# Opening LayerNorm of a two-block transformer kernel: squares around an early mean, and GpSimd taking more of the work

**Trace summary.** One profiled execution on the slowest core, in us unless ns is written; L12 is line 12 of the kernel. 1 busy time (PEld: TensorE's weight loads), 2 busy tenths in 40 slices (PEclk: granted clock), 3 DMA queues, 4 the chain that ended last, 5 costly groups with the idle time before them and its releaser, 6 DMA issues.

```text
span 3368.5 us, 48408 instructions
## 1 busy us (share of the span) xinstructions
PE 3289.0 (98%) x19118; PEld 2642.8 (78%) x19118; DVE 1785.0 (53%) x2417; ACT 1381.8 (41%) x2162; POOL 1298.7 (39%) x798
## 2 busy tenths in 40 slices
PE   7999999999999999999999999999999999999998
PEld 5877787677778878888787878888886887888886
DVE  7333325545346769777784352033364256555677
ACT  5333324344324464333443355233323363444544
POOL 2322115535322756545425654211122665444102
PEclk9999999999999999999999999999999999999999
DMA  4221213222325423333563333212333432445664
GB/s 120 79 64 58 70 58 110 71 95 70 128 89 209 140 79 106 101 94 104 192 199 94 94 119 119 67 57 85 112 122 108 132 94 66 137 142 194 225 194 141
DMA packets 404639, 381.99 MB, mean 113 GB/s; under 512 B 18464, under 2 KB 322464, under 8 KB 401600
## 3 DMA queue, kind: packets, MB, share of 16 engines
q1 hardware_dynamic: 373952, 332.77, 31.7%
q10 hardware_dynamic: 30464, 46.14, 4.0%
HBM read 291.91 MB, written 86.93 MB: 112 GB/s over the span
## 4 chain that ended last, share of the span: by engine, by line
PE 46%; DVE 3%; ACT 1%; issue 1%; POOL 0%; DMA 0%; DVEq 0%; ACTq 0%
PE psum L2046 20%; PE psum L4641 10%; PE psum L2684 7%; PE psum L1664 5%; PE psum L1711 1%; PE psum L2720 1%; PE psum L1701 0%; DVE conv L3056 0%; DVE acc L4677 0%; DVE w_lo L2579 0%; PE psum L1682 0%; PE psum L1684 0%; ACT w_hi L1978 0%; PE psum L4119 0%; DVE w_raw L4592 0%
## 5 line engine op out<-in xcount | busy, mean ns | idle before, releaser
L1997 POOL TENSOR_TENSOR w_lo<-w_raw,w_hi 128x1024 fp32r<-128x1024 f32 (+1 forms) x239 | 573.6, 2400 | 1120.6 <-ACT w_hi L1978 1100.9
L1978 ACT ACTIVATE w_hi<-w_raw 128x1024 fp32r<-128x1024 f32 (+1 forms) x243 | 251.3, 1035 | 452.3 <-PE psum L2046 429.6
L281 PE MATMUL psum<-x_hi,w_hi 128*128 128x512 f32 x832 | 361.0, 434 | 8.2 <-ACT gate L325 4.3
L2046 PE MATMUL psum<-x_hi,w_hi 128*128 128x512 f32 x912 | 342.2, 395 | 5.1 <-DVE acc L4677 2.6
L2046 PE MATMUL psum<-x_hi,w_lo 128*128 128x512 f32 x912 | 337.5, 390 | 0.0
L2046 PE MATMUL psum<-x_lo,w_hi 128*128 128x512 f32 x912 | 337.5, 390 | 0.0
L281 PE MATMUL psum<-x_hi,w_lo 128*128 128x512 f32 x832 | 328.0, 394 | 0.0
L281 PE MATMUL psum<-x_lo,w_hi 128*128 128x512 f32 x832 | 327.3, 393 | 0.0
L2046 PEld LDWEIGHTS psum<-x_hi,w_hi 128*128 128x128 f32 x912 | 171.2, 188 | 45.8 <-issue 6.4
L281 PEld LDWEIGHTS psum<-x_hi,w_hi 128*128 128x128 f32 x832 | 157.2, 189 | 56.3 <-issue 20.0
L2046 PEld LDWEIGHTS psum<-x_lo,w_hi 128*128 128x128 f32 x912 | 171.7, 188 | 37.1 <-issue 1.9
(11 more groups left out here) (812 smaller groups left out, 7775.1 us busy)
## 6 DMA issues: line engine op xcount, KB each, us to landing
w_raw<-in_w_in SPq DMA_DIRECT2D x105, 512.0 KB, 4.5
merge_raw<-gates ACTq DMA_DIRECT2D x48, 512.0 KB, 4.3
x_raw<-mlp_forms SPq DMA_DIRECT2D x76, 256.0 KB, 3.3
gates<-gate SPq DMA_DIRECT2D x32, 512.0 KB, 2.9
w_raw<-in_w_mlp_out SPq DMA_DIRECT2D x54, 256.0 KB, 3.0
mlp_forms<-mlp_staged SPq DMA_DIRECT2D x13, 1024.0 KB, 3.9
w_raw<-in_w_ffn_up SPq DMA_DIRECT2D x24, 512.0 KB, 3.9
ffn_x_raw<-ffn_forms SPq DMA_DIRECT2D x46, 256.0 KB, 3.9
```

Source lines behind the costliest of these rows:

```text
L281: last = pe.matmul(bank, w[:, k, :], x[:, k, half(h)], start=(k == 0 and j == 0), stop=(k == KT - 1 and j == 2))
L1978: act.activation(self.view(self.c.wh, i), self.view(self.c.wr, i), ACT.Copy).then_inc(self.sig["w_hi"], 1)
L1997: pool.tensor_tensor(self.view(self.c.wl, i), self.view(self.c.wr, i), self.view(self.c.wh, i).bitcast(F32), ALU.subtract).then_inc(self.s ...
L2046: last = pe.matmul(self.bank(t, h)[0:m, :], w[:, k, col:col + m], x(k)[:, 512 * h:512 * h + 512], start=(k == 0 and n == 0), stop=(k == nk ...
```

**Old kernel.**

| what | before |
|---|---|
| median of 3 runs (lowest to highest) | 3373.0 us (3372.93 to 3374.75) |
| profiled execution: span | 3368.5 us |
| TensorE (PE) busy | 3289.0 us, 98% of the span |
| VectorE (DVE) busy | 1785.0 us, 53% |
| ScalarE (ACT) busy | 1381.8 us, 41% |
| GpSimd (POOL) busy | 1298.7 us, 39% |
| granted TensorE clock, 0 to 10, 10 to 20, 20 to 30, 30 to 40, 40 to 50 us | 1.00, 0.80, 0.67, 0.85, 1.00 of full |
| TensorE busy in the same five stretches | 3.81, 6.61, 3.41, 9.79, 8.99 us of 10 |

**Reference program.**

```python
def layer_norm(x, w, b):
    x32 = x.astype(jnp.float32)
    mu = jnp.mean(x32, -1, keepdims=True)
    var = jnp.mean(jnp.square(x32 - mu), -1, keepdims=True)
    return ((x32 - mu) * lax.rsqrt(var + LN_EPS) * w + b).astype(x.dtype)
...
    x = layer_norm(x, ln_in_w, ln_in_b)
    for i in range(DEPTH):
        z = x @ w_in[i]
        z_ret, z_rwkv, z_gla, z_hgrn, z_gate = split_cols(z, GROUP_COLS)
```

**Modification.** The first half's mean is no longer taken ahead of the squares. VectorE adds the first two tiles of x (the pair p = 0), TensorE averages that sum alone ("shift", which times 4 stands for the whole mean), VectorE subtracts it from each tile into x_sq, and ScalarE squares that; the full mean is summed beside it, and the variance is the mean square minus the square of (mean - 4 shift). The centring of x itself comes later, four tiles by VectorE and four by GpSimd. GpSimd also takes three of the four pair sums of x, two of the four pair sums of the squares, the weight remainders of strips 0, 1 and 7, and the seven additions of the second half's sum. TensorE runs products of the ones with themselves, whose results nobody reads, ahead of, between and behind the sums. For the second half, the mean's sum moves from behind strip (0, 1) to behind (0, 2), and the variance's from behind (0, 3) to behind (0, 5); the order of the copies and additions on ScalarE and VectorE is changed to fit.

```diff
         def _(pe):
             pe.wait_ge(sig["ones"], 16)
-            norm.tensor_mean_by_pair(pe)
-            norm.tensor_var_by_pair(pe)
+            norm.tensor_sums(pe, core.ps[:, 7, 0:P])
...
-                if (h, j) == (0, 1):
+                if (h, j) == (0, 2):
                     norm.tensor_mean(pe, 1)
-                if (h, j) == (0, 3):
+                if (h, j) == (0, 5):
                     norm.tensor_var(pe, 1)
...
         def _(act):
...
-            norm.square(act, 0)
+            norm.square_spread(act)
+            norm.keep_mean(act)
             st.hi(act)
-            norm.deviation(act, 0)
+            norm.deviation_spread(act)
...
-            mixes(2)
-            norm.square(act, 1)
-            mixes(1)
-            mixes(1)
+            mixes(3)
+            norm.square(act, 1, range(6))
+            mixes(1)
+            norm.square(act, 1, range(6, KT))
+            mixes(2)
             norm.deviation(act, 1)
-            mixes(1)
             for kt in range(KT):
                 norm.hi(act, 1, kt)
-                if kt in (3, 4):
+                if kt in (1, 5):
                     mixes(1)
-            mixes(2 * KT - 7)
+            mixes(2 * KT - 8)
...
         def _(dve):
             dve.memset(eps[:, :], 1e-5).then_inc(sig["eps"], 1)
-            norm.add_pairs(dve)
-            norm.centre(dve, 0)
+            norm.add_pair(dve, 0, "pair_first")
+            norm.spread(dve)
+            for p in (2, 3):
+                norm.add_square_pair(dve, p, "sq_pair_late")
+            norm.offset(dve)
+            norm.centre_first(dve, 0, "centred_own")
+            norm.spread_out(dve)
+            norm.centre_first(dve, 1, "centred_own")
             dve.wait_ge(sig["consts"], 48)
-            dve.tensor_scalar(om[:, :], mu[:, :], -1.0, 1.0, ALU.mult, ALU.add).then_inc(sig["one_mu"], 1)
-            norm.add(dve, 1)
-            st.lo_of(dve, 0)
-            st.lo_of(dve, 1)
...
                 for kt in range(KT):
+                    if h == 0 and kt < 2:
+                        dve.wait_ge(sig["centred_own"], kt + 1)
+                    elif h == 0 and kt < 4:
+                        norm.centre_first(dve, kt, "centred_own")
+                        dve.wait_ge(sig["centred_own"], kt + 1)
+                    elif h == 0:
+                        dve.wait_ge(sig["centred_pool"], kt - 3)
                     norm.scale(dve, h, kt)
                     if kt:
                         norm.lo(dve, h, kt - 1)
                     if kt in between:
                         shifts(1)
-                    if h and kt == 3:
-                        st.lo_of(dve, 7)
                 norm.lo(dve, h, KT - 1)
             scales(0, ())
+            dve.tensor_scalar(om[:, :], mu[:, :], -1.0, 1.0, ALU.mult, ALU.add).then_inc(sig["one_mu"], 1)
             st.lo_of(dve, 2)
+            shifts(3)
             norm.centre(dve, 1)
-            shifts(2)
             norm.add_squares(dve, 1)
-            shifts(2)
-            scales(1, (3, 7))
-            shifts(2 * KT - 6)
+            shifts(3)
+            scales(1, (2, 6))
+            shifts(2 * KT - 8)
...
         def _(pool):
-            norm.add_square_pairs(pool)
+            norm.add_pair(pool, 1, "pair")
+            norm.add_pair(pool, 2, "pair")
+            norm.add_square_pair(pool, 0, "sq_pair")
+            norm.add_pair(pool, 3, "pair")
+            norm.add_square_pair(pool, 1, "sq_pair")
+            st.lo(pool, n=2)
+            st.taken(pool, norm.tm[0])
+            for kt in range(4, KT):
+                norm.centre_first(pool, kt, "centred_pool")
+            norm.add(pool, 1)
             for h, j in strips:
                 st.lo(pool, tiles[h, j][0])
```

More of the change, by code:

```diff
@@ L3184, in add, with pair @@
                               ).then_inc(self.sig["x_added"], 1)
[L3186 to L3194, removed]
-        t = self.tm[0]
[L3196 to L3200, removed]
+    def pair(self, p):
+        return self.sq[:, p, half(1)]
@@ new lines, in add_pair @@
+    def add_pair(self, eng, p, signal):
+        for k in (2 * p, 2 * p + 1):
+            eng.wait_ge(self.sig[f"x0{k}"], 16)
[5 more added lines that the diff above has]
+        dve.wait_ge(self.sig["shift"], 1)
+        for k in range(KT):
+            dve.wait_ge(self.sig[f"x0{k}"], 16)
+            dve.scalar_tensor_tensor(out=self.sq[:, k, half(0)], in0=self.shift(), scalar=-4.0, in1=self.raw[:, k, half(0)],
+                                     op0=ALU.mult, op1=ALU.add).then_inc(self.sig["off"], 1)
@@ new lines, in square_spread @@
+    def square_spread(self, act):
+        for k in range(KT):
+            act.wait_ge(self.sig["off"], k + 1)
+            act.activation(self.sq[:, k, half(0)], self.sq[:, k, half(0)], ACT.Square).then_inc(self.sig["sq"], 1)
+    def add_square_pair(self, eng, p, signal):
+        eng.wait_ge(self.sig["sq"], 2 * p + 2)
+        x = self.sq[:, 2 * p, half(0)]
+        eng.tensor_tensor(x, x, self.sq[:, 2 * p + 1, half(0)], ALU.add).then_inc(self.sig[signal], 1)
+    def keep_mean(self, act):
+        t = self.tm[0]
+        self.st.done(act, t)
+        self.st.out(act.activation(self.total[:, half(0)], self.st.bank(t), ACT.Copy), t)
@@ new lines, in offset @@
+    def offset(self, dve):
[7 more added lines that the diff above has]
+        t, d = self.tv[0], self.rstd[:, half(0)]
+        self.st.done(dve, t)
+        dve.wait_ge(self.sig["offset"], 2)
+        self.st.out(dve.tensor_tensor(d, self.st.bank(t), d, ALU.subtract), t)
@@ new lines, in deviation_spread @@
+    def deviation_spread(self, act):
+        r = self.rstd[:, half(0)]
+        self.st.taken(act, self.tv[0])
+        act.activation(r, r, ACT.Ln, bias=self.eps[:, 0:1]).then_inc(self.sig["log"], 1)
+        act.wait_ge(self.sig["log"], 1)
+        act.activation(r, r, ACT.Exp, scale=-0.5).then_inc(self.sig["rstd"], 1)
+    def centre_first(self, eng, k, signal):
+        x = self.raw[:, k, half(0)]
+        eng.tensor_tensor(x, x, self.total[:, half(0)], ALU.subtract).then_inc(self.sig[signal], 1)
@@ new lines, in tensor_sums, with idle, sum_, squares @@
+    def tensor_sums(self, pe, warm):
+        sig, mean, var = self.sig, self.tm[0], self.tv[0]
+        def idle(n):
+            for _ in range(n):
+                pe.matmul(warm, self.ones, self.ones, start=True, stop=True)
+        def sum_(t, x, first, last):
+            ins = pe.matmul(self.st.bank(t), self.ones, x, start=first, stop=last)
+            if last:
+                ins.then_inc(sig["mm"], 1)
+        def squares(p):
+            sum_(var, self.sq[:, 2 * p, half(0)], p == 0, p == KT // 2 - 1)
+        idle(8)
[20 more added lines that the diff above has]
+        idle(16)
@@ L3220, in centre, with square @@
                 self.st.out(ins, t)
-    def square(self, act, h):
-        for k in range(KT):
+    def square(self, act, h, ks):
+        for k in ks:
             if k < KT - 1:
-                act.wait_ge(self.sig["centred"], (KT - 1) * h + k + 1)
+                act.wait_ge(self.sig["centred"], k + 1)
             else:
                 self.st.taken(act, self.tm[h])
-            act.activation(self.sq[:, k, half(h)] if k or not h else self.partial(), self.raw[:, k, half(h)], ACT.Square
+            act.activation(self.sq[:, k, half(h)] if k else self.partial(), self.raw[:, k, half(h)], ACT.Square
                            ).then_inc(self.sig["sq"], 1)
[L3231 to L3244, removed]
     def partial(self):
@@ L3318, in first_products @@
         def first_products(pe, h):
[L3320 to L3323, removed]
             for kt in range(KT):
@@ L3327, in first_products @@
                     t, i = tiles[h, j]
+                    if kt == 0:
+                        st.start(pe, t)
+                        pe.wait_ge(sig["w_lo"], i + 1)
                     wh, wl = st.cube(core.wh, i), st.cube(core.wl, i)
```

**Outcome.** About level: a run takes 0.3% more time than it did.

The changed kernel takes 3386.02 us (median of 6 runs, 3382.05 to 3388.22) against 3375.51 us for the kernel before in the same comparison (6 runs, 3372.93 to 3376.64). The ratio is 1.003, with a 95% interval of 1.002 to 1.0041: about 10.5 us slower. The profiled execution took 3384.95 us, with a span of 3383.2 us; the profile of before has a span of 3368.5 us. That pair differs by 14.7 us and not by 10.5; the kernel before alone spreads over some 10 us from run to run (3370.91 to 3380.65 in the 27 runs that stand beside the first experiments), so the traces are used for where time goes and the medians for how much.

The account below looks back on a forecast made before the run. TensorE (98% busy) was taken to bound nearly the whole kernel, so opening losses stay. First products 5 us later plus 4 us second-half wait made about 8 to 9 us slower: 3381 us, between 3368 and 3389.

Parts of the forecast that it names:

- Turns of VectorE and GpSimd: Opening: VectorE and GpSimd take turns on SBUF operands; some 11 to 13 meetings of about 1 us cost 11 to 13.
- The gain of the early squares: Opening: centrings and full mean leave the chain; undisturbed, rstd near 20.5 us, first product near 23, about 7 us gained.
- First products about 5 us later: Opening: 11 to 13 us of turns on VectorE's chain make the first products end about 5 us later, not 7 earlier.
- Second half about 4 us: After the second half's later variance sum: some 20 us of work, about 16 covered by TensorE's strips, about 4 more waiting.

Follow-up runs that it names:

- the first experiments: Changed kernel with GpSimd's additions late (3381.7 us), second half's variance sum a strip earlier (3388.16), both edits (3379.76), or reciprocal deviation in PSUM (3380.26); before: 3373.83.
- the six edited kernels: Changed kernel with additions late, variance earlier, both, rstd in PSUM, second half as before, or that plus rstd in PSUM: 3381.7, 3388.16, 3379.76, 3380.26, 3380.92, 3375.51 us.

**Why the prediction was right, and where its sizes were off.**

The kernel became slower for two causes of about equal size. GpSimd was given work on SBUF operands during the stretch in which VectorE feeds the first products, and the two engines then hold each other up. And the second half's norm was put into a later order, in which its last x_lo comes too late for strip (1, 0). In the traces the first cost 6.9 us (strip (0, 2) starts at 51.45 us instead of 44.57), the second 6.8 us (46.87 instead of 40.06 us from there to the copy of strip (1, 0)). With the second half's order alone put back, the second cost was gone (40.10 us); which part of that order made it, the place of the two sums, the copies between them or the weight remainder given to GpSimd, was not separated. With the second half's order put back and the scalings' second operand moved to PSUM, the kernel took 3375.51 us against 3375.16 us for the kernel before, a ratio of 1.0002 (0.9993 to 1.0011).

The prediction was 3381 us, 8 to 9 us slower by its sum; measured were 3386.02 us, 10.5 us slower. Both of its terms were too small: about 5 and 4 us were forecast, and the traces show 6.9 and 6.8, together 13.7. That the sum came nearer to the measured difference than the terms to theirs is luck, as this pair of traces lies further apart than the medians. Point by point:

- **Turns of VectorE and GpSimd: right.** It said that a VectorE and a GpSimd operation that meet on SBUF operands take turns, and counted 11 to 13 such meetings of about 1 us. In the changed kernel 12 VectorE operations from 17 us on are drawn out, by 14.1 us in all: nine of 1.65 to 1.76 us instead of 0.68 to 0.75 (together 9.1 us), one in a pair of scalings (1.3 us), and two centrings ahead of rstd, 2.83 and 2.24 us instead of 0.68 (3.7 us). Two additions of squares before them (2.58 us together) are not counted. That they are turns on SBUF operands, and not another slowness, was shown twice: with GpSimd's seven additions held back until the last x_lo, the same operations took 0.68 to 0.75 us and strip (0, 2) started at 44.23 us; with only the scalings' second operand in PSUM, and GpSimd as busy as ever, the scalings took 0.75 us and the centrings beside them still 1.78.
- **The gain of the early squares: right that it exists, not measured in full.** The mean and the centring leave the chain ahead of rstd; that was put at 7 us undisturbed, with rstd near 20.5 us and the first product at 23. In the trace of the changed kernel rstd was ready at 23.38 us (26.07 before) and the first product came at 27.93 (30.21 before): 2.7 and 2.3 us earlier. Two centrings beside GpSimd's weight remainders, 2.83 and 2.24 us long, stand ahead of and behind the correction of the variance, at 17.25 and 20.61 us. This trace is one of the faster ones: in the six edited kernels, which do the same up to there, rstd is ready at 22.92 us once and at 24.89 to 25.51 us five times, where another VectorE operation ahead of it meets a weight remainder and lasts 2.88 us, where it took 0.69 in the changed kernel. No run took GpSimd out of that part, so the 7 us stay an estimate. In the nearest run, with the additions held back, the last product of the first two strips started only 0.6 us sooner than in the kernel before (41.73 against 42.31).
- **First products about 5 us later: mis-sized, 6.9 us.** This is the turns' 11 to 13 us less the gain of 7. The loop of scalings and x_lo starts 4.2 us earlier (23.49 against 27.71) and lasts 11.5 us longer (22.7 against 11.2 us, 1.4 of it for the two centrings that moved into it).
- **Second half about 4 us: the term that was most off, 6.8 us.** The step was that some 20 us of work follow the variance sum, and that TensorE has about 16 us of products to cover them. The cover was sized rightly: two strips of 5.45 us and seven eighths of a third are 15.7 us. The work took 22.0 us. The prediction took 5.7 us off the 25.7 us of the kernel before for one weight remainder that left VectorE's loop, but in that kernel's trace it lasts 1.23 us and VectorE waits 0.86 us ahead of it. Two scalings of 2.39 and 2.56 us beside weight remainders on GpSimd stay in the loop; the kernel before has two such operations too (2.38 and 2.53 us). TensorE then finished strip (1, 0) after a wait of 2.96 us, with its matmuls about 0.43 us apart at first instead of 0.227.
- **What the runs corrected in the theory:** the place of the variance sum alone is not the lever it was taken for. Moved one strip earlier, it won 1.6 us of the 5 expected, since the loop behind it grew from 22.0 to 26.1 us as a third VectorE operation met a weight remainder. The whole former order, both sums with the copies between them, won 6.8 us.

On the turns the Trainium skill has a rule, in "SBUF — State Buffer", section "Who interferes with whom": a VectorE instruction with two SBUF inputs contends with a GpSimd instruction that reads SBUF, and one with at most one SBUF input, outside the two-port modes, does not. The traces agree: 1.65 to 1.76 us with both operands in SBUF, 0.75 us for the same scaling with one of them in PSUM.

**What to carry to other kernels.**

Before work is moved from VectorE to GpSimd, look at what VectorE does in the same microseconds: where its operations read two SBUF operands, each GpSimd operation of 1.28 us drew one of 0.74 us out to about 1.7, so handing over seven additions off the critical path lengthened the critical path by as many turns: held back, they let the last x_lo end 7.4 us sooner. Either place GpSimd's work where VectorE waits or reads PSUM, or put one operand of the critical operations into a free PSUM bank, which brought the last x_lo 4.7 us forward here without moving any work. And when a sum is moved to a later place in the order, add up what has to follow it, meetings included, against the products that are left to cover it.

**What the runs showed of the hardware that was not expected.**

- **A turn is shorter than the two operations in a row.** Where both engines always have a next operation, the nine slow VectorE operations start 1.57 to 1.79 us apart, 1.68 in the mean (26.13 to 39.56 us), and GpSimd's six additions take 9.94 us, 1.66 each. By their records a GpSimd operation alone takes 1.28 us and a VectorE one 0.74, which would be 2.02; but alone each engine starts its next one a little before the record of the last ends, 1.23 and 0.66 us apart (GpSimd at 9.89 and 11.12 us, VectorE at 41.24 and 41.91), which is 1.89. So some 0.2 to 0.35 us of each turn overlap. VectorE pays most of it: its operations grow from 0.74 to about 1.7 us, GpSimd's additions only from 1.29 us (their median when held back until VectorE was done with x_lo) to 1.54. The Trainium skill, in "SBUF — State Buffer", section "SBUF: two separate sides", has the one that starts first keep the shared ports for its whole instruction and the other fully blocked; the traces show it blocked for most of it.
- **With the scaling reading PSUM, the operation behind it was shorter too.** With the scalings free of turns, x_lo took 0.82 to 1.12 us instead of 1.75, with GpSimd at the same pace.
- **TensorE's clock was full while the products that nobody reads ran, and fell in the wait behind them.** The windows of the changed kernel, columns: stretch, length, busy time and instructions of PE, PEld, DVE, ACT and POOL, granted clock, DMA share, GB/s:

```profile
10.00:20.00 10.00, 8.80 (x35) 4.53 (x34) 8.67 (x9) 5.27 (x8) 8.83 (x6) 1.00 0.98 279
20.00:30.00 10.00, 4.27 (x25) 3.70 (x25) 9.33 (x8) 4.08 (x5) 10.00 (x6) 0.83 0.44 127
30.00:40.00 10.00, 5.78 (x14) 3.56 (x13) 9.96 (x7) 1.77 (x3) 9.14 (x7) 0.50 0.00 0
```

Between 10 and 20 us the granted clock is 1.00, where the kernel before had 0.80; no run left those products out, so that they did it is not shown. From 30 to 40 us it is 0.50, the lower of TensorE's two levels (1.2 GHz), where the kernel before had 0.85. It fell between 26 and 28 us, while TensorE waited 5.73 us for the first x_lo; the two waits of 2.11 us that followed found it low already. With the scalings' operand in PSUM, the same window had 7.70 us busy and a clock of 0.98. The lower clock was not the cause of the late x_lo: with the additions held back, the last x_lo came 7.4 us sooner though the clock was 0.67 from 20 to 30 us.
